# Mixture-of-experts layer on one core: the experts' outputs are added to the residual in DRAM by scattering transfers, with six weight buffers and experts taken from the groups in turn

## The chip, the cores and the metric

The kernel runs on one core of a Trainium2 chip. The metric is device time in microseconds (us), the median of several runs. Engines are named as in the profile: PE (matrix products), DVE (vector), ACT (scalar), POOL (GpSimd) and SP (which here only issues transfers).

## The reference: what is computed

One decoder layer on 1024 tokens of width 1024, all in float32. An attention part gives `x + attn_out`; this case turns on the second half:

```python
x = x + attn_out                              # the residual, "x2" in the kernel
h = rmsnorm(x)
grp  = argmax(h @ w_grp)                      # one of 4 groups of experts per token
top2 = top_k(h @ w_exp inside that group, 2)  # 2 of the 8 experts of the group
w_top = softmax(top2 values) * group_prob
for e in range(32):                           # each token uses 2 of the 32
    a, u = h @ w_e_gate[e], h @ w_e_up[e]     # 1024 -> 256
    out += (silu(a) * u * gate[:, e]) @ w_e_down[e]   # 256 -> 1024
out = rmsnorm(x + out)
```

## The kernel before

The program is straight-line code for each engine; engines meet only at semaphores, and the order on each engine is the order in which its code is written. Attention and output projection take the first 790 us. The last projection tile leaves the residual `x2` (8 blocks of 128 tokens by 1024, 512 KB each) in SBUF, while `h_d` (the normalised rows) goes to DRAM.

**Routing.** DVE works out for every token its two experts (`onehot`), its rank within each expert (`slf`), and the matrix `in_row`, which has a one where a token has row r of its expert's tile. PE multiplies it with the tokens' numbers; the result, `ids`, lists for each expert the tokens of its 96 rows (CAP); rows without a token get a number out of range and are skipped by indirect transfers. Experts with more than 96 tokens overflow into two further tiles that are always run (SURE), and into a loop after them that this input never enters. DVE also works out `slot`, the row of the expert outputs that belongs to each token and choice, and `w12`, the two weights of each token.

**Expert stage.** 34 tiles (NB), one after the other. For tile n: POOL gathers the rows of `h_d` into `XG` (line 897), PE transposes them (2144), ACT and DVE copy them to `XT`, PE multiplies with `wgu` (gate and up, line 2153, 128 matmuls, called "up" below), DVE and ACT form the activation `aT` (1709 to 1716), PE multiplies with `wdn` (line 2161, "down"), and ACT and DVE copy the two halves of the product to `YO` (1160 and 1723), of which there are two buffers. ACT then issues a store of all 96 rows of `YO` to `Y_d` in DRAM (1163). PE's order is: up of n, transposes of n+1, down of n-1. SP loads the weights of tile n (lines 693, 694) into one of five buffers (RING) as soon as the down product of tile n-5 is done (`m_dn`). POOL gathers tile n once the transposes of tile n-2 are done (`m_tr`). The first five loads have conditions of their own; the fifth waits for `ids_ov`, the list of the overflow tiles.

**Last stage.** When all stores have landed, POOL gathers for every block of 128 tokens the two rows of each token from `Y_d` (16 indirect transfers, line 921, into `y1` and `y2`). DVE adds them to `x2` with the weights of `w12` (line 1775, two for each block), ACT squares and sums (1193), the inverse root is taken in batches of blocks (ACT 935 and 937, DVE 1760 to 1766), DVE scales (`k_final`, line 1769), and SP stores the block (749). Rows of `Y_d` that no tile writes are zeroed during the attention by SP (line 658, seven transfers).

Of the kernel before, what the change touches and what calls it, by code (L numbers as in the profile page):

```python
# [39 lines left out]
RING = 5  # L40
NTHR = (SEQ - 1) // CAP
NTILES = NE + MAX_OVF
NROWS = NTILES * CAP
# [157 lines left out]
def program(nc, a, out):  # L201
# [5 lines left out]
    with ctx:  # L207
# [40 lines left out]
        slot = small("slot", [P, 2, NT], u32)  # L248
# [58 lines left out]
        zrow = at("zrow", [P, D // 4], f32, ZE + 32 * KB)  # L307
# [16 lines left out]
        def ri(name, shape, dt=f32):  # L324
            n = 4
            for s in shape[1:]:
# [13 lines left out]
        in_tile = ri("in_tile", [P, 2, NT, OCOLS], f32r)  # L340
# [9 lines left out]
        in_row = at("in_row", [P, 2, NT, CAP], f32r, ZE + 24 * KB)  # L350
# [8 lines left out]
               for q, o in enumerate((ZE + 8 * KB, ZD, ZD + 24 * KB, ZB + 32 * KB, ZC))]  # L359
        wdn = [at(f"wdn{q}", [P, 2, D], f32, o)  # L360
               for q, o in enumerate((ZE, ZD + 16 * KB, ZD + 40 * KB, ZB + 48 * KB, ZC + 16 * KB))]

        y1 = at("y1", [P, NT, D], f32, ZD)
        y2 = at("y2", [P, NT, D], f32, ZD + 32 * KB)
        gfin = at("gfin", [P, D], f32, ZC)
# [10 lines left out]
        Y_d = nc.dram_tensor("Y_d", [NROWS, D], f32).ap()  # L376
# [65 lines left out]
        yz_st = sem("yz_st")  # L442
# [23 lines left out]
        xg_zero = sem("xg_zero")  # L466
# [19 lines left out]
        ovf_y = sem("ovf_y")  # L486

        k_in = [sem(f"k_in{t}") for t in range(NT)]
        k_acc = sem("k_acc")
# [11 lines left out]
        ZERO = 7  # L501
        ROUTES = ((0, 4, "0"), (4, 6, "1"), (6, 8, "2"))
        A_BATCH = ((0, 1), (1, 1), (2, 2), (4, 4))
        K_BATCH = ((0, 3), (3, 3), (6, 1), (7, 1))

        class Events:
# [8 lines left out]
            def did(self, name, ins, eng=None):  # L515
# [3 lines left out]
                if eng is not None:  # L519
# [9 lines left out]
                    + ["gs", "md", "tok0", "tok1", "sr", "r0", "in_row0", "in_row1", "ids", "vz", "cntb", "cmp", "v"]  # L529
                    + [f"s{k}" for k in (1, 2, 4, 8, 16)]  # L530
                    + ["exc", "eb", "ge", "geb", "rae", "rs", "p1", "sl", "r", "slot", "shf", "shi", "slo",
                       "in_tile", "in_tok0", "in_tok1", "ov_row0", "ov_row1", "gsum", "den0", "den", "w1", "w2",
                       "cj", "ej", "ejc", "nov", "info", "ids_ov"])
# [4 lines left out]
                              "fx6", "fx7", "rank", "cnt", "idt", "ido"])  # L538
# [13 lines left out]
        def _(sp_):  # L552
# [101 lines left out]
            def zero_rows(i):  # L654

                n0, n1 = (NB + (MAX_OVF - SURE) * j // ZERO for j in (i, i + 1))
                sp_.wait_ge(blk_zero, 3)
                sp_.dma_start(Y_d[n0 * CAP:n1 * CAP, :].rearrange("(p r) (q d) -> p (r q) d", p=CAP, q=4),
                              zrow[0:CAP].unsqueeze(1).broadcast_to([CAP, 4 * (n1 - n0), D // 4])).then_inc(yz_st, 16)

            stored = 0
            for f, x in enumerate(PLAN.full):
# [12 lines left out]
                if f in range(8, 8 + ZERO):  # L675
                    zero_rows(f - 8)
# [32 lines left out]
            with sp_.Fori(0, 3) as j:  # L709
                for p in range(2):  # L710
                    sp_.wait_ge(g_tr, 4 * j + (2 * p + 2))
                    sp_.dma_start(ot[:, p, :], O_d[ts(2 * j + (p + 2), P), :]).then_inc(o_in[p], 16)
                    sp_.wait_ge(x2_done, 4 * j + (2 * p + 2))
                    sp_.dma_start(xr[:, p, :], a["x"][ts(2 * j + (p + 2), P), :]).then_inc(r_in[p], 16)
                    h2_store(2 * j + p, p)
            for p in range(2):
                h2_store(6 + p, p)
# [3 lines left out]
            load_expert(1, 1)  # L721
            sp_.wait_ge(xg_in[0], 16)
            load_expert(2, 2)
# [11 lines left out]
            sp_.wait_ge(m_dn, NB - (NB - RING) % RING)  # L735
            sp_.dma_start(gfin[:], a["g_fin"]).then_inc(gfin_in, 16)
            sp_.wait_ge(m_dn, NB)
            n_ovf = sp_.value_load(info[0:1, 0:1], min_val=0, max_val=MAX_OVF - SURE)
            with sp_.Fori(0, MAX_OVF - SURE) as j:
                with sp_.If(j < n_ovf):  # L740
                    eid = sp_.value_load(info[0:1, bass.ds(j + 1 + SURE, 1)], min_val=0, max_val=NE - 1)
                    sp_.wait_ge(ovf_y, 16 * j + 1)
# [8 lines left out]
            for p in range(2):  # L751
                sp_.wait_ge(y_st[p], 16 * NB // 2 + 1)
# [3 lines left out]
        def _(pool):  # L756
            pool.sem_inc(m_tr, 2)
            nc.gpsimd.memset(ones[:], 1.0).then_inc(blk_zero, 1)
            nc.gpsimd.memset(zrow[:], 0.0).then_inc(blk_zero, 1)
# [30 lines left out]
            pool.wait_ge(blk_zero, 5)  # L790
# [95 lines left out]
            nc.gpsimd.memset(XG[0:CAP], 0.0).then_inc(xg_zero, 1)  # L886
            pool.wait_ge(xg_zero, 1)
# [4 lines left out]
            for n in range(NB):  # L892
# [4 lines left out]
                pool.indirect_dma_start(  # L897
                    out=XG[0:CAP, p, :], out_offset=None, in_=h2_d,
                    in_offset=bass.IndirectOffsetOnAxis(ap=ids[0:CAP, n:n + 1], axis=0),
                    bounds_check=SEQ - 1, oob_is_err=False).then_inc(xg_in[p], 16)  # L900
            pool.wait_ge(m_tr, 2 + NB)
            n_ovf = pool.value_load(info[0:1, 0:1], min_val=0, max_val=MAX_OVF - SURE)
            with pool.Fori(0, MAX_OVF - SURE) as j:
                with pool.If(j < n_ovf):
                    pool.wait_ge(ovf_y, 16 * j + 1)
                    nc.gpsimd.tensor_copy(out=idc[0:CAP, 0:1], in_=ids[0:CAP, bass.ds(j + NB, 1)]).then_inc(ovf_pool, 1)
                    pool.wait_ge(ovf_pool, j + 1)
# [5 lines left out]

            for p in range(2):
                pool.wait_ge(y_st[p], 16 * NB // 2 + 1)
            pool.wait_ge(yz_st, 16 * ZERO)
# [1390 lines left out]
```

## Time and profile before

| | |
|---|---|
| median of 3 runs | 1212.13 us (1211.62 to 1218.04) |
| span of the profiled execution | 1207.4 us, from its first to its last instruction |
| last routing and start of the first tile | about 790 to 814 us |
| expert stage, up of tile 0 to the end of the last down product | 814 to 1157.5 us |
| last stage | 1157.5 to 1207.4 us |

The profiled execution lists no time of its own beside its span; the span is 4.7 us under the median of the runs, which is what lies before the first and after the last instruction. All places below are in us from the start of the span. A "busy" PE is one with matmuls in flight.

### The profile page before, as it was taken

How to read it: one execution, taken by the hardware profiler on the slowest of the kernel's cores; microseconds unless marked ns; L12 is line 12 of the kernel's file. 1: busy time of each engine (PE TensorE's matmuls, PEld its weight loads, DVE VectorE, ACT ScalarE, POOL GpSimd, SP SyncE). 2: the span in 40 equal slices, each digit the busy share in tenths (PEclk: the TensorE clock that was granted, in tenths of full speed). 3: DMA queues.
4: the chain of work that ended last, by engine and by line, in shares of the span. 5: the costliest groups of instructions: out<-in, count | busy, mean ns of one | idle time of the engine just before them, and what ended most of it. 6: DMA issues, size and time to landing. Idle time of an engine off the chain costs nothing.

```text
span 1207.4 us, 29635 instructions
## 1 busy us (share of the span) xinstructions
PE 1099.9 (91%) x12090; PEld 898.5 (74%) x12090; DVE 596.5 (49%) x1584; ACT 381.1 (32%) x693; POOL 211.4 (18%) x460
## 2 busy tenths in 40 slices
PE   6999899999999999999999899959999999999930
PEld 5989788777788888888777688848777777776710
DVE  5341344224666666665685434474443433333338
ACT  6321112221555555544777122200111111111112
POOL 1030000000523332321484000010110000000031
PEclk9999999999999999999999899968999999999975
DMA  9020755371657887863421422169999999999656
GB/s 356 18 87 16 283 162 157 109 222 70 164 134 198 210 217 186 216 144 81 116 58 26 158 97 96 70 221 360 385 380 373 405 376 374 385 384 370 225 179 267
DMA packets 69431, 251.59 MB, mean 208 GB/s; under 512 B 22225, under 2 KB 30321, under 8 KB 59441
## 3 DMA queue, kind: packets, MB, share of 16 engines
q1 hardware_dynamic: 59376, 219.54, 54.3%
q0 software_dynamic: 6112, 16.79, 4.2%
q10 hardware_dynamic: 3808, 13.37, 2.9%
q8 instruction: 98, 1.61, 0.6%
q14 instruction: 37, 0.30, 0.1%
HBM read 205.34 MB, written 49.15 MB: 211 GB/s over the span
## 4 chain that ended last, share of the span: by engine, by line
PE 75%; DMA 10%; DVE 6%; issue 3%; POOL 2%; ACT 1%; SPq 1%; POOLq 0%; DVEq 0%; ACTq 0%
PE PS L2153 13%; PE PS L1829 12%; PE PS L2007 9%; PE PS L2161 8%; PE PS L2089 7%; PE PS L1818 6%; DMA wdn<-in_wdn 5%; PE PS L1985 4%; PE PS L1946 4%; PE PS L1986 3%; PE PS L2144 2%; DMA wst<-in_wt 1%; DMA k<-T_d 1%; PE PS L1864 1%; PE PS L1979 1%
## 5 line engine op out<-in xcount | busy, mean ns | idle before, releaser
L2153 PEld LDWEIGHTS PS<-XT,wgu 128*64 128x64 f32 x4352 | 185.7, 140 | 33.6 <-issue 32.3
L1090 ACT ACTIVATE pt<-PS,cst 128x512 f32<-128x512 f32 (+3 forms) x288 | 167.2, 650 | 108.5 <-PE PS L1986 82.6
L2153 PE MATMUL PS<-XT,wgu 128*64 128x96 f32 x4352 | 192.2, 250 | 7.6 <-issue 5.1
L1398 DVE CUSTOM_DVE_ANT_0 junkm<-PS,cst 128x512 f32<-128x512 f32 (+3 forms) x276 | 133.5, 531 | 77.5 <-PE PS L1946 75.4
L2007 PEld LDWEIGHTS PS<-V,pt 128*64 128x64 f32 x3840 | 121.7, 138 | 22.5 <-issue 10.4
L2007 PE MATMUL PS<-V,pt 128*64 128x65 f32 x3840 | 137.4, 225 | 0.1
L2161 PE MATMUL PS<-wdn,aT 128*96 128x512 f32 x272 | 122.7, 593 | 1.0 <-DVE YO L1723 0.9
L1829 PE MATMUL PS<-hTh,wth 128*128 128x512 f32 x256 | 102.7, 401 | 4.5 <-DVE wtl L1245 4.5
L1829 PE MATMUL PS<-hTh,wtl 128*128 128x512 f32 x256 | 100.6, 393 | 0.0
L1829 PE MATMUL PS<-hTl,wth 128*128 128x512 f32 x256 | 100.3, 392 | 0.0
L1709 DVE TENSOR_SCALAR ge<-PS 128x192 f32<-128x192 f32 x34 | 12.2, 358 | 164.3 <-PE PS L2153 164.3
L823 POOL TENSOR_SCALAR_AFFINE_SELECT pt<-pt 128x128 f32<-128x128 f32 x224 | 64.2, 292 | 163.2 <-ACT pt L1090 120.8
L897 POOL DMA_INDIRECT XG<-h_d,ids x34 | 32.7, 963 | 296.7 <-PE PS L2144 283.2
L2161 PEld LDWEIGHTS PS<-wdn,aT 128*96 128x96 f32 x272 | 41.7, 163 | 56.4 <-issue 56.3
L1946 PE MATMUL PS<-k,q 128*128 128x128 f32 (+3 forms) x324 | 79.9, 348 | 1.6 <-DMA k<-T_d 1.3
L1985 PE MATMUL PS<-q,k 128*128 128x512 f32 (+1 forms) x228 | 81.2, 370 | 0.0
L1986 PE MATMUL PS<-q,k 65*128 65x512 f32 (+1 forms) x240 | 76.4, 339 | 0.0
L1154 ACT ACTIVATE ge<-ge 128x192 f32<-128x192 f32 x34 | 12.3, 363 | 193.1 <-DVE ge L1709 193.1
L1946 PEld LDWEIGHTS PS<-k,q 128*128 128x128 f32 (+1 forms) x324 | 56.7, 191 | 10.1 <-DMA k<-T_d 1.9
L1829 PEld LDWEIGHTS PS<-hTh,wth 128*128 128x128 f32 x256 | 48.5, 190 | 15.7 <-DVE wtl L1245 5.1
L1829 PEld LDWEIGHTS PS<-hTl,wth 128*128 128x128 f32 x256 | 48.5, 190 | 10.8 <-issue 1.0
L988 ACT ACTIVATE thi<-PS,cst 128x512 fp32r<-128x512 f32 x32 | 21.8, 686 | 109.1 <-PE PS L1829 88.5
(275 smaller groups left out, 1654.8 us busy)
## 6 DMA issues: line engine op xcount, KB each, us to landing
wgu<-in_wgu SPq DMA_DIRECT2D x34, 2048.0 KB, 14.0
wdn<-in_wdn SPq DMA_DIRECT2D x34, 1024.0 KB, 23.7
q<-T_d SPq DMA_DIRECT2D x58, 256.0 KB, 4.3
k<-T_d SPq DMA_DIRECT2D x58, 256.0 KB, 5.4
Y_d<-YO ACTq DMA_DIRECT2D x34, 384.0 KB, 10.1
wst<-in_wt SPq DMA_DIRECT2D x16, 512.0 KB, 6.6
T_d<-thi SPq DMA_DIRECT2D x16, 512.0 KB, 2.6
T_d<-tlo SPq DMA_DIRECT2D x16, 512.0 KB, 3.9
```

The costliest lines, as they stand in the source:

```text
L823: ins = nc.gpsimd.affine_select(out=o, in_=o, compare_op=ALU.is_ge, fill=0.0, base=0, pattern=[[1, P]], channel_multiplier=-1)
L1090: ins = nc.scalar.activation(pt[:, (n + 2) % 6, 0:nt * P], PS[:, n % 3, 0:nt * P], ACT.Exp, scale=C("slopes", h, h + 1), bias=C("kb", w, w ...
L1398: V_.tensor_tensor_reduce(out=junk_[:, 0:L], in0=PS[:, bank, 0:L], in1=tab, scale=1.0, scalar=-3e38, op0=ALU.add, op1=ALU.max, accum_out=m ...
L1818: ins = mm(o, x[:, k, t * P:(t + 1) * P], wv[w][:, k, :], start=(k == 0 and x is hTh and w == 0), stop=(k == KC - 1 and w == 1))
L1829: ins = mm(PS[:, 2 * p + h, :], w[:, p, k * P:(k + 1) * P], x[:, k, h * 512:(h + 1) * 512], start=(k == 0 and w is wth and x is hTh), stop ...
L1946: ins = mm(PS[:, bank, 0:nk * P], q_[:, t * P:(t + 1) * P], k_[:, k0 * P:(k0 + nk) * P], start=True, stop=True)
L1985: mm(o, k1[:, j * P:(j + 1) * P], q1[:, q], start=True, stop=False)
L1986: ins = mm(o, k2[0:HD + 1, j * P:(j + 1) * P], q2[0:HD + 1, q], start=False, stop=True)
L2007: ins = mm(PS[h * HD:(h + 1) * HD, O_BANK[b % 2], (t % 4) * VW:(t % 4 + 1) * VW], pt[0:rows, (n + 2) % 6, q * P + h * HD:q * P + (h + 1) * ...
L2089: ins = mm(PS[:, 2 + h, :], x[:, t % 2, k, :], w[:, k, h * 512:(h + 1) * 512], start=(k == 0 and x is oth and w is woh), stop=(k == KC - 1 ...
L2153: ins = mm(PS[h * HD:(h + 1) * HD, 2 + p, f * CAP:(f + 1) * CAP], wgu[q][:, c, lo:lo + HD], XT[:, p, c, :], start=(c == 0 and f == 0), sto ...
L2161: ins = mm(PS[0:CAP, 5 + h, :], aT[:, p, c, :], wdn[q][:, c, h * 512:(h + 1) * 512], start=(c == 0), stop=(c == 1))
```

## The change

- `Y_d` and `slot` are gone. The residual goes to DRAM as it is made: SP stores each block of `x2` to `x2_d` (`x2_store`, 8 transfers of 512 KB between the other transfers of the projection). The seven zeroing transfers and the memset of `XG` are gone.
- The weight of each row of each tile (`wrow`) is worked out beside `ids`, by a second set of 16 small matmuls; DVE forms the weights (in two parts, `whl`, so that their products are exact) and the matrices `oh_w` before it. The overflow tiles' weights come out of the overflow product, which is three times as wide. `m_out` multiplies by `wrow` while it copies to `YO`.
- POOL issues, in place of ACT, an indirect transfer from `YO` to the token's rows of `x2_d` that adds (`compute_op=ALU.add`), one for each tile, behind the gather of the tile four later.
- Tiles are taken in the order `EXPERT`: one of each group in turn, so that four tiles in a row touch different tokens. The last two scatters, of the overflow tiles, each wait for the scatter before.
- Six weight buffers in place of five; the sixth lies where `x2` was. `in_row` moves there too, so DVE waits for the stores of `x2` before it writes it.
- The last stage: SP waits for all scatters, loads the 8 blocks of `x2_d` with plain transfers into `xf`, and squares, roots, scaling and stores follow in batches of 2, 3, 2 and 1 blocks.

```diff
-RING = 5
+RING = 6
+EXPERT = tuple(NE // 4 * (n % 4) + n // 4 for n in range(NE))
...
-K_BATCH = ((0, 3), (3, 3), (6, 1), (7, 1))
+K_BATCH = ((0, 2), (2, 3), (5, 2), (7, 1))
...
+            def x2_store(t):
+                sp_.wait_ge(x2_done, 2 * t + 2)
+                sp_.dma_start(x2_d[t * P:(t + 1) * P, :], x2[:, t, :]).then_inc(x2_st, 16)
...
             sp_.wait_ge(h_lg, 8)
-            load_expert(3, 3)
-            sp_.wait_ge(dve_did, DV.of("ids_ov"))
-            load_expert(4, 4)
+            load_expert(EXPERT[3], 3)
+            sp_.wait_ge(x2_st, 16 * NT)
+            sp_.wait_ge(pe_did, PEV.of("wrow"))
+            load_expert(EXPERT[4], 4)
+            sp_.wait_ge(dve_did, DV.of("wrow_ov"))
+            load_expert(EXPERT[5], 5)
+            sp_.dma_start(gfin[:], a["g_fin"]).then_inc(gfin_in, 16)
             for n in range(RING, NE):
                 sp_.wait_ge(m_dn, n - RING + 1)
-                load_expert(n, n % RING)
+                load_expert(EXPERT[n], n % RING)
...
-            sp_.wait_ge(ovf_y, 16 * n_ovf + 1)
+            for p in range(2):
+                sp_.wait_ge(y_st[p], 16 * NB // 2)
+            sp_.wait_ge(ovf_y, n_ovf + 1)
+            for t in range(NT):
+                sp_.dma_start(xf[:, t, :], x2_d[t * P:(t + 1) * P, :]).then_inc(k_in[t], 16)
             for t in range(NT):
                 sp_.wait_ge(k_out, t + 1)
-                sp_.dma_start(out[t * P:(t + 1) * P, :], y1[:, t, :]).then_inc(k_st, 16)
+                sp_.dma_start(out[t * P:(t + 1) * P, :], xf[:, t, :]).then_inc(k_st, 16)
...
+            def scatter(n):
+                p = n % 2
+                col = EXPERT[n] if n < NE else n
+                pool.wait_ge(m_y0, n + 2)
+                pool.wait_ge(m_y1, n + 2)
+                if n >= NE:
+                    pool.wait_ge(y_st[1 - p], 16 * ((n + 1) // 2))
+                pool.indirect_dma_start(
+                    out=x2_d, out_offset=bass.IndirectOffsetOnAxis(ap=ids[0:CAP, col:col + 1], axis=0),
+                    in_=YO[0:CAP, p, :], in_offset=None, bounds_check=SEQ - 1, oob_is_err=False,
+                    compute_op=ALU.add).then_inc(y_st[p], 16)
+
+            for n in range(NB):
+                gather(n)
+                if n == 4:
+                    pool.wait_ge(x2_st, 16 * NT)
+                if n >= 4:
+                    scatter(n - 4)
+            for n in range(NB - 4, NB):
+                scatter(n)
...
             def m_out(n):
                 p = n % 2
                 act.wait_ge(m_dn, n + 1)
-                act.wait_ge(y_st[p], 16 * (n // 2) + 1)
-                copy(YO[0:CAP, p, 0:512], PS[0:CAP, 5, :]).then_inc(m_y0, 1)
-                act.wait_ge(m_y0, n + 2)
-                act.wait_ge(m_y1, n + 2)
-                act.dma_start(Y_d[n * CAP:(n + 1) * CAP, :], YO[0:CAP, p, :]).then_inc(y_st[p], 16)
+                if n >= 2:
+                    act.wait_ge(y_st[p], 16 * (n // 2))
...
+                copy(YO[0:CAP, p, 0:512], PS[0:CAP, 5, :], scale=wrow[0:CAP, col:col + 1]).then_inc(m_y0, 1)
...
-            for t in range(NT):
-                dve.wait_ge(k_in[t], 32)
-                for k, y in enumerate((y1, y2)):
-                    V_.scalar_tensor_tensor(out=x2[:, t, :], in0=y[:, t, :], scalar=w12[:, k, t:t + 1],
-                                            in1=x2[:, t, :], op0=ALU.mult, op1=ALU.add).then_inc((link, k_acc)[k], 1)
...
+            for b, (t0, w) in enumerate(K_BATCH):
+                k_roots(b)
+                for t in range(t0, t0 + w):
+                    dve.wait_ge(k_in[t], 16)
+                    k_final(t)
```

The order of instructions changes at three places that matter. The first is DVE in the routing, between the one-hot rows (`in_row<-slf`) and the count of the tiles (`cntb`, `cmp`, `vt`). Before:

```order
L1559 TENSOR_TENSOR in_row<-slf,cst 128x768 x2
L1636 TENSOR_SCALAR ids<-PS 96x32
L1639 MEMSET vt 128x96
L1641 COPY cntb<-PS 128x32
L1559 TENSOR_TENSOR cmp_155<-cntb,cst 128x320
```

And after:

```order
L1586 TENSOR_TENSOR in_row<-slf,cst 128x768 x2
L1587 TENSOR_REDUCE s_167<-el 128x8
L1666 TENSOR_SCALAR s_167<-s_167 128x8
L1586 TENSOR_TENSOR s_167<-s_167 128x8
L1668 RECIPROCAL w_68<-s_167 128x8
L1586 TENSOR_TENSOR w_68<-w_68,s_167 128x8
L1670 CAST whl<-w_68 128x16
L1586 TENSOR_TENSOR whl<-w_68,whl 128x16
L1673 TENSOR_SCALAR ids<-PS 96x32
L1586 TENSOR_TENSOR oh_w<-onehot,whl 128x8x32 x4
L1679 MEMSET vt 128x96
L1681 COPY cntb<-PS 128x32
```

Seven small operations (the weights) now stand ahead of `ids`, and four of `oh_w` behind it. Five of the seven stood behind the copy of the first tile before.

The second place is DVE just ahead of the copy of the first tile (`XT<-PS`), at the end of the chain that places the tokens (`slf`, `shi`, `slo`). Before:

```order
L1560 TENSOR_REDUCE slf<-sel 128x16
L1660 TENSOR_SCALAR slot<-slf 128x16
L1662 TENSOR_SCALAR shi<-slf 128x16
L1664 TENSOR_SCALAR shi<-shi 128x16
L1665 SCALAR_TENSOR_TENSOR slo<-shi,slf 128x16
L1696 COPY XT<-PS 128x384
```

And after:

```order
L1587 TENSOR_REDUCE slf<-sel 128x16
L1700 TENSOR_SCALAR shi<-slf 128x16
L1702 TENSOR_SCALAR shi<-shi 128x16
L1703 SCALAR_TENSOR_TENSOR slo<-shi,slf 128x16
L1707 COPY wrow<-PS 96x32
L1586 TENSOR_TENSOR wrow<-wrow,PS 96x32
L1741 COPY XT<-PS 128x384
```

`slot` is gone and two operations of `wrow` have come in. Behind the copy, the read of `ids` for the overflow tiles moves from ahead of the first tile's activation to behind it.

The third place is POOL in the expert stage, with what each transfer waits for. Before:

```order
L779 TENSOR_TENSOR rstd<-rstd,nz 128x1 [waits rs_mid]
L886 MEMSET XG 96x2048 [waits g_mm]
L897 DMA XG<-h_d,ids 96x1024 [waits h_st1,h_st0,m_tr,dve_did,xg_zero]
L897 DMA XG<-h_d,ids 96x1024 [waits m_tr] x31
L897 DMA XG<-h_d,ids 96x1024 [waits dve_did,m_tr]
```

And after (`x_d` is `x2_d`, given whole):

```order
L906 DMA XG<-h_d,ids 96x1024 [waits h_st1,h_st0,m_tr,dve_did,g_mm]
L906 DMA XG<-h_d,ids 96x1024 [waits m_tr] x4
L918 DMA x_d<-YO,ids 1024x1024 [waits m_y1,m_y0,x2_st]
L906 DMA XG<-h_d,ids 96x1024 [waits m_tr]
L918 DMA x_d<-YO,ids 1024x1024 [waits m_y1,m_y0]
```

POOL's queue carried 34 gathers in this stage; it now carries a scatter behind each gather from the fifth on.

## Rows read from the trace of the kernel before

**Rows 1.** Windows of core 0: length, busy us, PEclk, DMA share, GB/s.

```profile
820.00:1130.00 310.00, 303.43 (x4513) 227.29 (x4510) 118.73 (x220) 44.11 (x92) 29.64 (x31) 0.99 1.00 379
...
1162.00:1186.00 24.00, 0.00 (x0) 0.00 (x0) 15.49 (x17) 6.25 (x12) 16.97 (x16) 0.50 0.91 325
```

**Rows 2.** Timeline of SP, weight loads: start, us, instruction.

```profile
838.96 0.33 SPq L693 DMA_DIRECT2D wgu<-in_wgu  x1
...
1022.87 0.33 SPq L693 DMA_DIRECT2D wgu<-in_wgu  x1
...
1115.06 0.33 SPq L693 DMA_DIRECT2D wgu<-in_wgu  x1
```

**Rows 3.** Timeline of PE, expert stage; in brackets idle time before, and its releaser.

```profile
1033.42 5.50 PE L2153 MATMUL PS<-XT,wgu 128*64 128x96 f32 x128 [0.90 <-DMA wdn<-in_wdn]
...
1098.77 0.55 PE L2153 MATMUL PS<-XT,wgu 128*64 128x96 f32 x8 [1.01 <-issue]
...
1109.41 1.23 PE L2153 MATMUL PS<-XT,wgu 128*64 128x96 f32 x25 [1.41 <-issue]
```

**Rows 4.** Page, part 6 and DMA view: KB each, median us from issue to landing.

```profile
wgu<-in_wgu SPq DMA_DIRECT2D x34, 2048.0 KB, 14.0
wdn<-in_wdn SPq DMA_DIRECT2D x34, 1024.0 KB, 23.7
...
Y_d<-YO ACTq DMA_DIRECT2D x34, 384.0 KB, 10.1
...
xr<-in_x SPq DMA_DIRECT2D x8, 512.0 KB, 3.3
...
XG<-h_d,ids POOLq DMA_INDIRECT x34, 10.4
```

**Rows 5.** Page, part 3: packets and MB of the queue of indirect transfers.

```profile
q0 software_dynamic: 6112, 16.79, 4.2%
```

**Rows 6.** Timeline of DVE, routing and start of the first tile.

```profile
799.23 0.88 DVE L1559 TENSOR_TENSOR oh_tok<-onehot,cst 128x256 fp32r<-128x256 f32 x2
...
805.46 0.19 DVE L1636 TENSOR_SCALAR ids<-PS 96x32 uint32<-96x32 f32 x1 [1.91 <-PE PS L2127]
...
813.40 0.56 DVE L1696 COPY XT<-PS 128x384 f32<-128x384 f32 x1
...
814.42 0.72 DVE L1559 TENSOR_TENSOR in_tile<-in_tile,cst 128x176 fp32r<-128x176 f32 x2
```

**Rows 7.** Timeline of PE, up products of tiles 0 and 1.

```profile
814.06 7.57 PE L2153 MATMUL PS<-XT,wgu 128*64 128x96 f32 x128 [1.07 <-ACT XT L930]
...
826.54 5.67 PE L2153 MATMUL PS<-XT,wgu 128*64 128x96 f32 x68 [2.72 <-issue]
```

**Rows 8.** Chain that ended last, in order of time: start, us, what.

```profile
806.69 4.71 DMA XG<-h_d,ids
...
1013.56 29.63 DMA wdn<-in_wdn
...
1158.29 2.99 DMA Y_d<-YO
```

**Rows 9.** Timeline of all engines from the last tile on.

```profile
1157.52 0.69 DVE L1723 COPY YO<-PS 96x512 f32<-96x512 f32 x1 [3.83 <-PE PS L2161]
...
1169.30 2.60 DVE L1775 SCALAR_TENSOR_TENSOR x<-y,w,x 128x1024 f32<-128x1024 f32 x2 [11.10 <-DMA y<-Y_d,slot]
...
1199.54 0.15 DVE L1760 TENSOR_SCALAR nv<-ssq 128x1 f32<-128x1 f32 x1
...
1200.49 3.68 DVE L1769 SCALAR_TENSOR_TENSOR y<-x,rstd,gfin 128x1024 f32<-128x1024 f32 x3
...
1171.94 1.06 ACT L1193 ACTIVATE junk<-x 128x1024 f32<-128x1024 f32 x1 [13.83 <-DVE x L1775]
...
1162.28 0.96 POOL L921 DMA_INDIRECT y<-Y_d,slot  x1 [39.38 <-DMA Y_d<-YO]
...
1182.81 1.01 POOL L921 DMA_INDIRECT y<-Y_d,slot  x1 [0.30 <-issue]
```

More of the change, by code:

```diff
@@ L349, in program @@
         assert _io[0] <= 25 * KB, _io[0]
-        in_row = at("in_row", [P, 2, NT, CAP], f32r, ZE + 24 * KB)
+        in_row = at("in_row", [P, 2, NT, CAP], f32r, ZB + 24 * KB)
+        oh_w = at("oh_w", [P, 2, NT, 2, NE], f32r, ZE + 28 * KB)
         XG = at("XG", [P, 2, D], f32, ZD + 48 * KB)
@@ L358, in program, with late @@
         wgu = [at(f"wgu{q}", [P, KC, 2 * DE], f32, o)
-               for q, o in enumerate((ZE + 8 * KB, ZD, ZD + 24 * KB, ZB + 32 * KB, ZC))]
+               for q, o in enumerate((ZE + 8 * KB, ZD, ZD + 24 * KB, ZB + 32 * KB, ZB, ZC))]
         wdn = [at(f"wdn{q}", [P, 2, D], f32, o)
[L361 to L365, printed above, removed]
+               for q, o in enumerate((ZE, ZD + 16 * KB, ZD + 40 * KB, ZB + 48 * KB, ZB + 16 * KB, ZC + 16 * KB))]
+        xf = at("xf", [P, NT, D], f32, ZD)
+        dead = (4 * COL["dist"][0] + 31) // 32 * 32
+        gfin = at("gfin", [P, D], f32, dead)
+        _do = [dead + 4 * D]
+        def late(name, shape, dt=f32):
+            n = 4
+            for s in shape[1:]:
+                n *= s
+            t = at(name, shape, dt, _do[0])
+            _do[0] += (n + 31) // 32 * 32
+            assert _do[0] <= 4 * COL["distc"][1]
+            return t
+        wrow, wdc = late("wrow", [P, NTILES + 1]), late("wdc", [P, 1])
+        whl = late("whl", [P, 2, 2, NT], f32r)
         junk3 = at("junk3", [P, D], f32, ZB + 60 * KB)
@@ L537, in program @@
         PEV = Events(pe_did, ["cum", "hk", "trk", "hv", "fx0", "ok", "trv", "fx1", "fx2", "ov", "fx3", "fx4", "fx5",
-                              "fx6", "fx7", "rank", "cnt", "idt", "ido"])
+                              "fx6", "fx7", "rank", "cnt", "idt", "wrow", "ido"])
         def flat(b, n=2):
@@ L890, in _, with gather @@
                 pool.wait_ge(h_st[p], 16 * NT // 2)
-            for n in range(NB):
+            def gather(n):
                 p = n % 2
+                col = EXPERT[n] if n < NE else n
                 pool.wait_ge(m_tr, n + 1)
@@ L1637, in _ @@
                                        op0=ALU.add))
+            for k in range(2):
+                for h in range(2):
+                    tt(f"oh_w{k}{h}", oh_w[:, k, :, h, :], onehot[:, k], bc(whl[:, h, k].bitcast(f32), NE), ALU.mult)
             D_("vz", V_.memset(vt[:], 0.0))
@@ L1659, in _ @@
             red("r", slf[:], sel[:], ALU.add)
-            D_("slot", V_.tensor_scalar(out=slot[:], in0=slf[:], scalar1=(CAP - 1) / 2, scalar2=None, op0=ALU.add))
             D_("shf", V_.tensor_scalar(out=shi[:], in0=slf[:], scalar1=1.0 / CAP, scalar2=ROUND, op0=ALU.mult,
@@ L1693, in overflow_ids @@
                                               scalar1=float(SEQ), scalar2=None, op0=ALU.add))
+                D_("wo_hi", V_.tensor_copy(out=wrow[0:CAP, NE:NTILES], in_=PS[0:CAP, 4, OCOLS:OCOLS + MAX_OVF]))
+                tt("wrow_ov", wrow[0:CAP, NE:NTILES], wrow[0:CAP, NE:NTILES],
+                   PS[0:CAP, 4, 2 * OCOLS:2 * OCOLS + MAX_OVF], ALU.add)
             def x_copy(p):
@@ L2129, in _ @@
             PEV.did("idt", ins)
+            for k in range(2):
+                pe_.wait_ge(dve_did, DV.of(f"oh_w{k}1"))
+                for t in range(NT):
+                    ins = mm(PS[0:CAP, 4, 64:64 + 2 * NE], in_row[:, k, t, :],
+                             oh_w[:, k, t].rearrange("p h e -> p (h e)"),
+                             start=(k == 0 and t == 0), stop=(k == 1 and t == NT - 1))
+            PEV.did("wrow", ins)
             def overflow_ids():
-                pe_.wait_ge(dve_did, DV.of("ids"))
+                pe_.wait_ge(dve_did, DV.of("wrow"))
                 for k in range(2):
```

182 lines of the change are left out of this document (84 added, 98 removed), and 3 rows, old and new, of the table DV.

## The prediction

> **What bounds the kernel now.** I read the windows first, then the timelines of SP and PE in the expert stage, then all engines after the last tile. From 820 to 1130 us PE has matmuls in flight for 303.4 of 310 us, and the DMA engines are busy for all of it, at 379 GB/s [rows 1]. Two resources are full at once, so it must be asked which one is late. SP's loads say so: each waits for the down product of an earlier tile, so their spacing is PE's period. From 838.96 to 1022.87 it is 19 periods of 9.68 us; over all 28 periods to 1115.06 it is 9.86 [rows 2]. PE runs at its own pace for some 20 tiles and then loses (9.86 - 9.68) x 28 = 5.1 us. PE's timeline shows where: the first wait for a `wdn` load stands at 1033.42, and two holes named "issue" (1.0 and 1.4 us) follow while the DMA engines are still full [rows 3]. That load took 29.6 us from its issue [rows 8], and five buffers allow just about that: three periods, 29.0 us.
>
> The transfers' own arithmetic agrees. One tile brings 2048 + 1024 KB of weights (3.146 MB) and stores 384 KB (0.393 MB) [rows 4]. The indirect queue moved 16.79 MB, half of it gathers of `h_d` and half the last stage's [rows 5], since both fetch 2048 rows of 4 KB: 0.247 MB for each tile. Together 3.786 MB, at 379 GB/s 9.99 us, against PE's 9.68. DMA loses 0.31 us a tile, and the lead that it has at tile 5 is used up at tile 22 (the wait at 1033.42): it was 17 x 0.31 = 5.3 us.
>
> After the last down product (1157.5) comes a tail of 49.9 us. The copy, the store (2.99) and POOL's start take it to 1162.3 [rows 8, 9]; then POOL issues 16 gathers until 1183.8, one every 1.25 us or slower; DVE's two additions for a block take 2.6 us; the last three scalings end at 1204.2 [rows 9]. DMA runs at 325 GB/s in this stretch [rows 1]: the 8.4 MB gathered, and POOL's issuing, both set the pace.
>
> **Part by part: the start.** The seven weight operations fit in the 1.91 us that DVE waits for PE ahead of `ids` [rows 6]; they are of the 0.2 us kind, 1.5 us together. So the first gather starts as before. The four `oh_w` operations cost what `oh_tok` costs, 0.44 each, 1.8 us; the two of `wrow` 0.4 us, less 0.2 for `slot`. DVE's chain to the copy at 813.40 has no other slack, so up of tile 0 starts 2.0 us later than 814.06 and ends at 823.7 [rows 6, 7]. The tables behind the copy grow by four operations of 0.36 [rows 6] and lose five small ones that moved: done before 823.7. But before, the overflow's `ids` stood ahead of the first activation, which so waited for the overflow product: 16 matmuls of some 0.1 us and the read, 1.7 us of the 4.9 between the end of up of tile 0 (821.63) and up of tile 1 (826.54) [rows 7]. That read is now behind the activation: 823.7 + 3.2 = 826.9. Cost of the start: **+0.4 us**. The wait for the stores of `x2` costs nothing: the last is issued with the last `x2` block at about 789 and an unloaded 512 KB transfer lands in 3.3 us [rows 4], ten before `in_row` is written. The extra 16 matmuls lie under the first gather's 4.71 us [rows 8].
>
> **The attention and the projection** lose 7.3 MB of zeroing and gain 4.2 MB of stores, both where DMA is far from full and PE sets the pace. Nothing either way; if the zeroing did delay something, the gain is below 1 us.
>
> **The expert stage.** The copies to `YO` multiply now; a DVE operation on PSUM of 512 elements costs the same either way. ACT no longer issues the store; it had time. What counts is the transfer. Taken away: 0.393 MB each tile. Added: 0.247 MB (only rows with tokens) that must be read from DRAM, added and written. The trace has no such transfer. Lower bound: it costs as a gather of the same rows, 3.640 MB, 9.60 us a tile, so DMA gains 0.08 a tile and never becomes late. Upper bound: I take four times that (read, read, add, write, none overlapped), 4.38 MB, 11.56 us. I take twice: a row fetched as the gather fetches it, and stored as the store does, 3.887 MB, 10.26 us a tile. That loses 0.58 a tile over 28 tiles, 16.2 us, of which the lead of 5.3 and another 1.7 cover 7: the fifth load no longer waits for `ids_ov` and fills a gap. DMA is then late by **+9.2 us** at the last tile, and PE loses that in place of its present 5.1: **-5.1**. Six buffers cannot change this: they let loads queue earlier, but the DMA engines are already always busy, so the loads land no earlier.
>
> The trace shows nothing on the price of adding. The Trainium skill (Collectives: The Full Stack, "The bandwidth ceiling") states that an add in the DMA datapath costs no cycles of its own but needs two source reads on one ring, which halved the rate measured there. No run here shows it yet. By it the result would be the 1200 us below; by the gather's price alone, 1191.
>
> Late scatters: POOL starts one about 5.1 us after the transposes whose end also released the gather; its `YO` buffer is needed 17.7 us later. Under load gathers and stores land in 10.4 and 10.1 us [rows 4], so there is cover unless a scatter takes 1.7 times a gather.
>
> **The tail.** With E = 1157.5: the last copy is done at E + 0.7. The scatter of tile 32 left at about E - 2.9 and lands, like an unloaded gather, in 4.7 us [rows 8], E + 1.8, up to 1.5 later with the addition. Scatter 33 waits for it, starts 0.9 later, lands at E + 7.4 to E + 10: SP loads at **E + 9**. Block 0 lands 3.3 later [rows 4], one each 1.38 us (0.524 MB at 379) behind it. ACT squares in 1.06 plus 0.2; DVE takes 1.23 for each scaling and 0.95 for each of four batches of roots [rows 9], 13.6 us from E + 9 + 6.6, with 0.6 of idle time: last scaling at +20.8, and 3.2 from there to the end as before. The 8.4 MB in and out need 22.1 + 3 us at 379 GB/s, the same within 1. End at E + 33, where it was E + 49.9: **-16.9 us**. If the add is slow or the loop of the overflow part, which now stands behind the scatters on ACT and DVE, is not hidden by the loads, up to 3.5 of it is lost.
>
> **Sum:** 1207.4 + 0.4 - 5.1 + 9.2 - 16.9 = 1195.0; with the 4.7 between span and median, **1200 us**.
>
> **Rivals.**
> - *The addition is cheap* (up to 1.5 gathers, 9.93 us a tile: 7 us lost over 28 tiles, all covered). PE never waits: 1207.4 + 0.4 - 5.1 - 16.9 + 4.7 = **1190.5 us**. For it: only rows with tokens move, and DRAM reads and writes may overlap. Against: DMA engines are at their limit. Chance 0.28.
> - *The addition is dear, and the result slower.* From three gathers' cost on (10.91 a tile, 34.4 - 7 = 27.4 us late) the tail's gain and the 5.1 are eaten and 6 more. At four: 11.56, 45.6 us late, **1236 us**. For it: no spare DMA time at all. Against: the share of scatters in the bytes is small. Chance 0.15.
> - *POOL's one queue holds up gathers and scatters.* If the two need 12 us a tile in their queue, 2.3 x 31 = 71 us come in: **1271 us**. Against: the last stage pushed 16 gathers through the same queue at full rate [rows 1, 9]. Chance 0.04.
> - *Gains and losses cancel:* between 2.6 and 3 gathers' cost, 21 to 27 us late, 1206 to 1218, taken as **1212**. Chance 0.10.
> - *The change doesn't shorten the tail as much*: loads wait for a late chain of scatters and the loops; half the gain, about **1205**. Chance 0.06.
>
> **How the numbers follow.** The forecast of twice a gather's cost has 0.37 and gives 1200. Its own range is 1194 to 1206. The range 1187 to 1216 leaves out the two slow rivals (0.19). A difference below 0.5%, 6 us, can't be told from none. Faster: 0.28 + 0.37 + 0.06 = 0.71; same 0.10; slower 0.19.
>
> **What would show it.** Up of tile 1 near 827. The loads' spacing: 9.68 to the end if the add is cheap, 9.68 and then 10.2 to 10.3 if it costs two, and above 10.9 if the slow rival holds; the mean time from a scatter's issue to landing beside the gather's. Six buffers with a full DMA should leave the landing times of `wdn` longer, not shorter. In the tail, SP's first load 9 us after the last down product, and no 16 indirect transfers. The prediction is wrong if the price of the add lies outside one and a half to two and a half gathers, or if PE waits for something other than `wdn`.

## The result, and the profile after

The changed kernel takes 1227.12 us (median of 5 runs, 1220.78 to 1229.16); the kernel before, run beside it, 1215.51 us. Ratio 1.0092, 95% interval 1.0063 to 1.0121: slower by 0.9%. The profiled run took 1224.38 us with a span of 1222.6, which is 15.2 us over the span before. (An execution is about 1.8 us longer than its span in every run listed here. The other 2.9 of the 4.7 us between span and median before came from a profiled execution that was faster than the median; here the two differ by 4.5 us, so that the sum of the prediction isn't touched by it.)

Cut at the points that the prediction used, the start of up of tile 1 and the end of the last down product:

| part | before | after | difference | predicted |
|---|---|---|---|---|
| to up of tile 1 | 826.5 | 828.1 | +1.5 | +0.4 |
| from there to the end of the last down product | 330.9 | 359.0 | +28.1 | +4.1 |
| tail | 49.9 | 35.5 | -14.4 | -16.9 |

The tail gave nearly all that was promised; the expert stage took back twice as much. The rows behind it, first from the engines' timelines of the changed kernel (they answer to [rows 7, 9]):

```profile
828.07 5.50 PE L2199 MATMUL PS<-XT,wgu 128*64 128x96 f32 x128 [1.05 <-ACT XT L959]
...
1183.42 3.65 PE L2207 MATMUL PS<-wdn,aT 128*96 128x512 f32 x8 [0.93 <-DVE YO L1770]
...
1190.15 1.40 POOL L918 DMA_INDIRECT x_d<-YO,ids  x1 [4.64 <-DMA x_d<-YO,ids]
...
1197.71 3.84 SPq L759 DMA_DIRECT2D xf<-x_d  x8
...
1218.26 1.28 DVE L1820 SCALAR_TENSOR_TENSOR xf<-xf,rstd,gfin 128x1024 f32<-128x1024 f32 x1
```

The window of the stage (length, busy us of PE, PEld, DVE, ACT and POOL, PEclk, DMA share, GB/s), against [rows 1]:

```profile
840.00:1130.00 290.00, 268.68 (x3839) 199.21 (x3834) 103.98 (x188) 40.79 (x80) 64.97 (x54) 0.97 0.98 340
```

The group of PE's up products says what it waited for (busy us, mean ns, idle before, with tiles 0 and 1 in it):

```profile
L2199 PE MATMUL PS<-XT,wgu 128*64 128x96 f32 x4352 | 198.8, 254 | 25.2 <-DMA wdn<-in_wdn 14.7 <-issue 9.3 <-ACT XT L959 1.1
```

The DMA view, against [rows 4, 5]: the indirect queue (packets, MB, share of 16 engines) and the issues (KB, median us to landing):

```profile
q0 software_dynamic: 7616, 16.80, 5.8%
...
wgu<-in_wgu SPq DMA_DIRECT2D x34, 2048.0 KB, 17.2
wdn<-in_wdn SPq DMA_DIRECT2D x34, 1024.0 KB, 41.0
...
XG<-h_d,ids POOLq DMA_INDIRECT x34, 10.7
x_d<-YO,ids POOLq DMA_INDIRECT x34, 11.8
```

And the chain that ended last, in order of time:

```profile
889.44 38.65 DMA wdn<-in_wdn
...
940.00 45.87 DMA wdn<-in_wdn
...
997.81 44.24 DMA wdn<-in_wdn
...
1052.33 44.90 DMA wdn<-in_wdn
...
1108.55 43.70 DMA wdn<-in_wdn
```

PE waits for `wdn`, as foretold, but the loads take some 44 us in place of 29.6 [rows 8]. And something doesn't fit the prediction's picture of a full pool of DMA engines: bytes fell (3.64 MB a tile in place of 3.79), the rate fell too, from 379 to 340 GB/s, and the mean share of busy engines is 0.98. A gather or a scatter still lands in 11 to 12 us. One mean over 16 engines can't show why a load is so late.

The 28.1 us are not all idle time. Between the cuts of the table PE has no matmul in flight for 24.4 us, where it was 4.7 (+19.7), and its matmuls fill 334.6 us where they filled 326.2 (+8.4). The last section says where the second part comes from.

The trace keeps every landing apart: a load of two transfers has 32, two for each of the 16 DMA engines. An analysis of these records (not a view of the profile) gives, for the weights of tile n, the first, the median and the last landing:

```
load   before                   changed kernel           changed, rows spread
 5     847.1 / 850.2 /  855.1   843.6 / 848.3 /  855.4   (a record is missing)
13     925.9 / 932.8 /  939.1   915.9 / 934.4 /  951.2   922.4 / 926.7 /  932.5
21    1002.6 /1011.9 / 1021.9  1004.9 /1014.5 / 1042.0  1000.3 /1011.6 / 1018.2
25    1041.5 /1050.4 / 1062.7  1049.0 /1059.1 / 1084.9  1043.0 /1054.1 / 1062.9
33    1123.2 /1127.1 / 1140.1  1138.8 /1145.6 / 1168.8  1121.5 /1134.0 / 1140.6
```

In the changed kernel, load 25 has sixteen landings between 1049.0 and 1053.2 and sixteen between 1065.0 and 1084.9: half of the engines are 12 to 36 us behind the rest, and PE waits for the last one. (I read the first sixteen as eight engines with both transfers, and not as all engines with the first: eight lie within 1049.0 to 1050.7 and eight within 1051.5 to 1053.2.)

**Theory.** Suppose that row r of a tile always goes to the same engine (six rows an engine), and a tile's tokens fill its rows from 0 up. Counted from the reference's inputs, the 32 experts have 30 to 154 tokens, so rows 0 to 5 hold a token in all 34 tiles (204 rows) and rows 90 to 95 in few:

```
tokens in rows 0-5, 6-11, ... 90-95, summed over the 34 tiles
204 199 198 198 198 192 181 162 132 115 92 66 48 30 19 14     mean 128
```

Gathers and scatters skip empty rows, so both load the first engines most, and the weights, spread evenly, land when the fullest engine is done. Before, the stores moved all 96 rows and were even. Call this **U**. Its rivals: **P**, the pool of the prediction, with the add simply dearer than thought (from the pace alone, 10.8 us a tile, one would say 2.8 gathers); and **Q**, that the second transfer of each tile in POOL's queue is what delays.

### The profile page after: what moved, and what is told of

Same layout as the page of the kernel before. It is cut to its first block, busy times and chain, and to the rows that moved or that the text cites. A ratio compares the mean times of both kernels' runs of the same rounds, so it can differ in the third digit from the quotient of the medians.

```text
span 1222.6 us, 29632 instructions
## 1 busy us (share of the span) xinstructions
PE 1112.5 (91%) x12106; PEld 907.2 (74%) x12106; DVE 581.6 (48%) x1582; ACT 384.1 (31%) x693; POOL 242.2 (20%) x476
## 4 chain that ended last, share of the span: by engine, by line
PE 64%; DMA 23%; DVE 5%; issue 4%; SPq 2%; ACT 2%; POOL 1%; DVEq 0%; POOLq 0%; ACTq 0%
DMA wdn<-in_wdn 18%; PE PS L1866 12%; PE PS L2044 9%; PE PS L2126 7%; PE PS L2199 7%; PE PS L1855 5%; PE PS L2022 4%; PE PS L2207 4%; PE PS L1983 4%; PE PS L2023 3%; DMA wst<-in_wt 1%; DMA k<-T_d 1%; PE PS L1901 1%; PE PS L2190 1%; PE PS L2016 1%
## 5 line engine op out<-in xcount | busy, mean ns | idle before, releaser
L2199 PEld LDWEIGHTS PS<-XT,wgu 128*64 128x64 f32 x4352 | 192.0, 143 | 52.0 <-issue 50.8
L2199 PE MATMUL PS<-XT,wgu 128*64 128x96 f32 x4352 | 198.8, 254 | 25.2 <-DMA wdn<-in_wdn 14.7
L1182 ACT ACTIVATE ge<-ge 128x192 f32<-128x192 f32 x34 | 12.4, 363 | 213.4 <-DVE ge L1754 213.4
L918 POOL DMA_INDIRECT x_d<-YO,ids x34 | 48.8, 1435 | 136.1 <-DVE YO L1770 131.5
L1016 ACT ACTIVATE thi<-PS,cst 128x512 fp32r<-128x512 f32 x32 | 21.8, 686 | 113.5 <-PE PS L1866 91.5
```

The source lines that it names most:

```text
L2199: ins = mm(PS[h * HD:(h + 1) * HD, 2 + p, f * CAP:(f + 1) * CAP], wgu[q][:, c, lo:lo + HD], XT[:, p, c, :], start=(c == 0 and f == 0), sto ...
```

## The experiments

Ratios are to the kernel before, run beside each. "Stage" is the table's second line, in the profiled run.

| run | median us | ratio (95%) | stage | tail |
|---|---|---|---|---|
| before | 1215.51 | | 330.9 | 49.9 |
| changed | 1227.12 | 1.0092 (1.0063-1.0121) | 359.0 | 35.5 |
| e1 rows spread | 1196.62 | 0.9880 (0.9857-0.9904) | 331.6 | 35.3 |
| e2 no add | 1201.52 | 0.9932 (0.9910-0.9954) | 338.0 | 34.5 |
| e3 small store | 1191.06 | 0.9839 (0.9815-0.9863) | 325.6 | 34.6 |
| e4 five buffers | 1224.39 | 1.0113 (1.0088-1.0138) | 362.1 | 35.2 |
| e5 full store | 1199.98 | 0.9880 (0.9852-0.9907) | 335.7 | 34.3 |
| e6 spread, no add | 1198.28 | 0.9892 (0.9854-0.9930) | 331.9 | 34.9 |
| e7 rows mirrored | 1226.39 | 1.0097 (1.0065-1.0128) | 360.4 | 34.7 |
| e8 spread, five buffers | 1195.38 | 0.9866 (0.9838-0.9893) | 333.4 | 34.8 |
| e9 before, stores on six engines | 1232.64 | 1.0162 (1.0139-1.0185) | 350.9 | 52.2 |
| e10 before, gathers spread | 1213.91 | 1.0016 (0.9998-1.0035) | 331.2 | 50.5 |
| e11 the same, all rows right | 1211.80 | 0.9993 (0.9979-1.0007) | 333.5 | 51.7 |

**e1, spread rows.** Row 6j + i of a tile takes the token of rank 16i + j, so that every block of six rows holds its share. Two tables of constants; no instruction changes.

```diff
-    put("iota", np.arange(CAP))
+    put("iota", np.arange(CAP) % 6 * 16 + np.arange(CAP) // 6)
-    put("rows", np.arange(CAP) - (CAP - 1) / 2)
+    put("rows", np.arange(CAP) % 6 * 16 + np.arange(CAP) // 6 - (CAP - 1) / 2)
```

> The changed kernel with one thing altered: the rank of a token in its expert maps to row 6 x (rank mod 16) + rank / 16 of the tile in place of row = rank, so that the 64 tokens of an average tile stand 4 in each block of 6 rows and not 6 in the first 11 blocks. Theory U (the 16 DMA engines each serve one block of 6 rows of an indirect transfer; the low blocks are always full, so the engines that serve them carry nearly all gathered and scattered rows, and a weight load is only complete when the most loaded engine is): the last landing of a load falls back behind the median one by far less than the 15 to 25 us in the changed kernel, PE loses about 8 in place of 35 us in the expert stage, time near 1200 us, about 27 below the changed kernel. Theory P (the added transfers are dear as such, whatever rows they take; the sum of their time on the engines is what counts): no change, 1222 to 1230 us. Theory Q (POOL's queue or the scatters' latency hold PE up): no change either.

Measured 1196.62, in ratio some 26 us under the changed kernel (0.0212 of 1215), with the same bytes, transfers and additions. That refutes P and Q as the cause. Spreading also parts rows that stood next to each other, but the packets of the indirect queue cost the same in both (mean 262 ns here, 263 in the changed kernel), so this isn't what helps. The window and the landing of `wdn`:

```profile
840.00:1130.00 290.00, 283.81 (x4210) 210.07 (x4207) 112.82 (x203) 44.60 (x87) 71.58 (x59) 1.00 1.02 360
```

```profile
wdn<-in_wdn SPq DMA_DIRECT2D x34, 1024.0 KB, 25.3
```

PE is busy for 283.8 of 290 us, where it was 268.7, at a granted clock of 1.00 where it was 0.97, and `wdn` lands in 25.3 us in place of 41.0.

**e2, no addition; e3, a small store.** e2 scatters without adding (the output holds the last write of a row). e3 stores 48 KB to a scratch tensor in place of the scatter (the experts' sum is left out).

```diff
# e2
-                    in_=YO[0:CAP, p, :], in_offset=None, bounds_check=SEQ - 1, oob_is_err=False,
-                    compute_op=ALU.add).then_inc(y_st[p], 16)
+                    in_=YO[0:CAP, p, :], in_offset=None, bounds_check=SEQ - 1, oob_is_err=False).then_inc(y_st[p], 16)
# e3
-                pool.indirect_dma_start(out=x2_d, ...)
+                pool.dma_start(Y_d[n * CAP:(n + 1) * CAP, 0:128], YO[0:CAP, p, 0:128]).then_inc(y_st[p], 16)
```

> The changed kernel, with the scatters writing and not adding (what is left out: the sum, so each token's row ends as the last write). One scattered row of 4 KB costs an engine 327 ns with the add and a gathered one 198. Both theories expect a gain: theory U from the most loaded engine, 204 rows x 0.13 us = 26 us less there, but PE then still waits for it, so 1205 to 1212 us. Theory P, by the mean of 128 rows, 17 us less: 1208 to 1212 us. If the add itself is not what makes it slow (theory Q), the time stays within 5 us of the changed kernel.

> The changed kernel, with each scatter replaced by a plain store of 48 KB from the same buffer by the same engine (what is left out: the experts' outputs never reach the residual). All theories that put the loss on the scatters' bytes expect PE to run at 9.68 us a tile to the end: about 35 us less in the expert stage and some 5 less in the tail, 1187 to 1193 us. If PE still waits for weights, the loss is in the other parts (six buffers, the order of the experts, the loads' conditions).

e3 shows the floor: PE is nearly alone in setting the pace (288.17 of 290 us), stage 325.6. In us, e3 is where all theories had it, and e2 came out 4 us below the lower edge of U's band. But the kernel before was itself 5 us faster beside these runs (1210.28); by the ratios e2 would be 1207.2 beside 1215.51, inside U's band and 1 us below P's, and e3 1195.9, 3 us above its own. So the level of e2 doesn't decide between U and P. The uneven load without the addition costs 12.4 us of stage over the floor of e3, with it 33.4: this loss takes both, an uneven load and a row that costs more.

**e4, five buffers.**

```diff
-RING = 6
+RING = 5
-            load_expert(EXPERT[5], 5)
```

> The changed kernel with five weight buffers in place of six. Theory U and theory P: the slowest DMA engine is never without work in either, so within 5 us of the changed kernel. Rival: the sixth buffer buys time, and five make it slower by 8 us or more; or the sixth lets the engines drift apart and five are faster.

1.0113 against 1.0092, intervals overlapping: the sixth buffer bought nothing that can be measured.

**e5, a full store.** POOL issues a plain store of all 96 rows in place of the scatter (the experts' sum is left out).

```diff
-                pool.indirect_dma_start(out=x2_d, ...)
+                pool.dma_start(Y_d[n * CAP:(n + 1) * CAP, :], YO[0:CAP, p, :])
```

> The changed kernel with POOL issuing, in place of each scatter with addition, a plain store of all 96 rows (0.393 MB, more bytes than the scatter's 0.247) to a scratch tensor; the output then lacks the experts' sum. Uneven engines: the store's rows are spread evenly over the 16 engines, so only the gathers are uneven, as before the change. The stage loses what it lost before (about 5 us) and the tail is the new one: 1195 to 1200 us. If what costs is that a second transfer of each tile stands in POOL's queue, or the bytes taken together, this one is no faster than the changed kernel without addition (1201.5) and may reach 1215 to 1225.

It moves more bytes than e2 (0.393 MB a tile against 0.247), from the same queue, and its stage is 2 us shorter (in ratio 0.9880 against 0.9932, the intervals don't overlap); 1199.98 us is at the upper edge of what U gave:

```profile
840.00:1130.00 290.00, 279.98 (x4165) 207.45 (x4163) 111.07 (x201) 43.75 (x85) 43.34 (x58) 1.00 1.00 376
```

Bytes are not the currency: 376 GB/s here and 340 in the changed kernel, with PE busier here.

**e6, spread rows and no addition** (e1 and e2 together).

> The changed kernel with spread rows and plain scatters (no addition; the output then holds the last write only). Uneven engines: with both the price and the unevenness gone, 3.640 MB a tile lie below PE's pace on every engine, PE is never late, and the time is that of the run with tiny stores, 1189 to 1194 us. If the addition's price and the unevenness were one effect counted twice, it stays near the spread run's 1196.6.

Missed: 1198.28 (four runs, 1194.15 to 1205.24), not to be told from e1. `wdn` does land earlier, in 19.8 us, and no wait for it is left; but PE still has 6.6 us of holes named "issue", where e3 has 1.8. The last section comes back to them. For the add this means that with even engines its price doesn't show beyond the noise: the stage takes 331.9 us without it and 331.6 with it (e1). With uneven engines it is 338.0 (e2) and 359.0: unevenness costs 6 us without the addition and 27 with it.

**e7, mirrored rows.** Row 95 - r takes the token of rank r.

```diff
+    put("iota", CAP - 1 - np.arange(CAP))
+    put("rows", (CAP - 1) / 2 - np.arange(CAP))
```

> The changed kernel, with a token of rank r put in row 95 - r of its tile, where it was row r: every block of six rows swaps its load with the block at the other end, and nothing else changes. The theory of the uneven engines says that it only matters how uneven the blocks are, not which ones are full: the same time as the changed kernel, 1220 to 1230 us, with as large a spread between the first and the last of the 16 landings of a weight load. A rival says that the order of the rows mattered for another reason in the run with spread rows (rows next to each other are slow, or the low partitions are): then this run has rows next to each other too, but at the other end; if the low partitions are special it falls to 1195 to 1210. A second rival, that any other order is as good as spread, gives 1197.

1226.39, as the changed kernel: neither the low rows nor a changed order matter by themselves, only how uneven the blocks are. Load 25 lands between 1057.9 and 1093.2.

**e8, spread rows and five buffers** (e1 and e4 together).

> The changed kernel with spread rows and five weight buffers in place of six, to see whether the sixth is worth anything once the engines carry even loads. A balanced engine needs about 10.3 us a tile against PE's 9.68 and so sets the pace with either number of buffers: within 3 us of the spread run with six buffers (1193 to 1200 us). If what was left of the unevenness was hidden by the sixth buffer, it is 1202 to 1212.

1195.38, as e1. The best two kernels of this study are e1 and e8, 1.2 to 1.3% under the kernel before and 2.1 to 2.2% under the changed one; they can't be told apart.

**e9 to e11, the kernel before with spread rows.** e9 uses e1's tables and puts the rows back in order in the store's address pattern; e10 and e11 leave the store plain and work out the rows of the last stage in six DVE operations.

```diff
# e9
-Y_d[n * CAP:(n + 1) * CAP, :], YO[0:CAP, p, :]
+Y_d[n * CAP:(n + 1) * CAP, :].rearrange("(j i) d -> i j d", i=6), YO[0:CAP, p, :]
# e11: slot = 96 tile + 6 rank - 95 floor(rank / 16)
+D_("sq1", V_.tensor_scalar(out=slf[:], in0=slo[:], scalar1=1.0 / 16, scalar2=2.5, ...))
...
```

> The kernel before, with the tokens of a tile spread over the rows as in the spread run, and the rows of each tile's store put back in order by its address pattern; bytes and instructions are the same. Uneven engines: its gathers are half of the uneven load, so the spread between landings (up to 20 us before) shrinks and with it PE's 5 us of waits; but the mean engine still needs 9.99 us a tile against PE's 9.68, so that 0 to 5 us are won: ratio to the kernel before 0.996 to 1.000. The pooled arithmetic of the prediction gives 1.000. If spread rows help by something that has nothing to do with the scatters, it gains as much as the spread run did against the changed kernel, some 25 us (0.98).

> The kernel before with its tokens spread over a tile's rows; the stores stay plain (all 96 rows, one after another), and the rows that the last stage fetches are worked out in six more small DVE operations (about 1 us, in a wait). Uneven engines: the gathers, the only uneven load of this kernel, become even, so the landings of one weight load lie closer than the 20 us of before, and PE wins back part of its 5 us of waits; the mean engine is still 0.3 us a tile behind PE. Ratio to the kernel before 0.996 to 1.000. The pooled arithmetic of the prediction: 1.000 to 1.001. If spread rows help by something that has nothing to do with what a scatter costs, it gains some 25 us (0.98).

> As the last run of the kernel before with spread rows, with the last stage now fetching the row in which each token stands (in the last two runs of this kind it fetched rows of other tokens, as many and of the same size). The same loads and the same number of operations, so the same time: ratio to the kernel before 0.998 to 1.004. The landings of one weight load lie within 6 us of each other, where they lay up to 20 us apart, and nothing is won by it, because before the change even the most loaded engine still landed in time for PE. If the wrong rows had hidden a gain, it shows here as 0.985 to 0.995.

In e9 and e10 I had inverted the permutation, so the last stage fetched rows of other tokens (the output is not the layer's); number and size of the transfers are right. e9 missed for another reason, and is the most telling of the three. Its pattern has an outer dimension of six, and of the 32 landings of load 25, twenty lie between 1049.2 and 1052.8 and twelve between 1068.0 and 1077.0: six of the 16 engines carried all stores. The Trainium skill (DMA: Bandwidth & Descriptors, "Why a DMA increments its semaphore by 16 and not by 1") says that a transfer runs on the largest number of engines, up to 16, that divides the outer dimension of both patterns. The trace agrees: twelve late landings are two for each of six engines, and the stores' queue has 340 packets fewer than before (3468 against 3808), ten for each of the 34 stores, as if six engines in place of 16 each closed it with a small packet. So an uneven load without any addition or second queue entry makes this stage 20 us longer, too.

e10 and e11 take the unevenness out of the kernel before: load 25 lands within 9.3 us in e11 (forecast: 6), where it took 21.2. It buys nothing, 0.9993 (0.9979 to 1.0007). Before the change PE lost only 1.3 us to late `wdn`, so the fullest engine was not late enough to matter.

## Why the prediction was wrong

**The arithmetic of one pool (the step that failed).** "Together 3.786 MB, at 379 GB/s 9.99 us" and "3.887 MB, 10.26 us a tile" divide all bytes by one rate, as if every engine carried the mean. In their place, time per engine, from the packets' own times (window 840 to 1120, an analysis of the packet records):

```
mean ns of a packet    gather row  store/scatter row     16 KB of wgu   8 KB of wdn
before                    198         166 (store)             687           335
changed                 263 for both; half of them at 327       705           343
e2 (no add)             183 for both, median 159              717           343
```

An engine carries eight packets each of `wgu` and `wdn` a tile. The fullest has 204/34 = 6.0 rows of the indirect transfers a tile, the mean engine 3.76; with spread rows, by the same count, the fullest has 141/34 = 4.15. Beside the sum, the measured pace of the last landing:

```
                       us a tile, fullest engine                     pace, from loads
before           8 x 1.022 + 6 x 0.166 + 6 x 0.198        = 10.4     10.2 (5 to 33)
changed          8 x 1.048 + 6 x (0.198 + 0.327)          = 11.5     11.2 (5 to 33)
e2               8 x 1.060 + 12 x 0.183                   = 10.7     10.5 (5 to 33)
e1               8 x 1.021 + 4.15 x 2 x 0.262             = 10.3     10.4 (13 to 33)
e9               8 x 1.004 + 16 x 0.166 + 3.76 x 0.204    = 11.5     11.1 (5 to 33)
```

The sums hold within 3%. For the mean engine the changed kernel's sum is 8 x 1.048 + 3.76 x 0.525 = 10.4, close to the 10.26 of the prediction: the pool had the mean right, but each load waits for the fullest engine, with 11.5. Which engine serves which rows is not in the records; that it goes by blocks of six is inferred from the counts and from e1, e7 and e9. The store of before cost every engine 1.0 us a tile; the scatter costs the fullest 6 x 0.327 = 2.0 and the emptiest almost nothing. The "+9.2" and the "-5.1", +4.1 together, measured +28.1, of which +19.7 is idle time of PE and +8.4 longer matmul time at a lower granted clock. What of the 8.4 would be left at the full clock isn't shown: with the loads setting the pace, a faster PE could simply wait longer.

**The price of the addition** lay in the range that the prediction gave (one and a half to two and a half gathers): half of the changed kernel's indirect packets took 327 ns, which I take for the added rows, 1.65 of the gather's mean of 198 and twice the 159 at which half of e2's packets stand. The sum for "twice" was made for even engines, and that kernel exists: e1 at 0.988 of 1212.13 is 1197.6, against the 1200 forecast. That it is so near is in part luck: in e1's span the start is 1.6 us and the tail 2.2 us over the forecast, the stage 3.4 us under it. The Trainium skill (Collectives: The Full Stack, "The bandwidth ceiling") has the add needing two source reads and the rate halved; on the factor the trace agrees, 327 against 159 ns, while the two reads show in no row here.

**What would show it.** I had written that a period above 10.9 would mean an add of three gathers' cost. The loads' spacing was 10.8 over all, 10.4 up to load 20 and 11.4 behind it, and the inference would have been wrong: the test couldn't tell a dear row from an unevenly placed one. The rival "dear addition" thus had nearly the right pace for a reason that isn't so. "PE waits for `wdn`" and "landings of `wdn` longer" held.

**PE's 5.1 us of waits before** (the term -5.1) were read as weights that come late. Between the cuts of the table PE idles for 4.7 us in the kernel before, and only 1.3 of it end with `wdn`. e11 has no unevenness and no wait for `wdn`, and idles for 6.6 us; e6, which moves fewer bytes than the kernel before, for 7.5. Only e3, with the fewest bytes, has less, 2.8. Its stage is 5.3 us shorter than before, but 3.4 of that is matmul time: in the kernel before, up of tile 1 still ran at the lower granted clock (0.50 from 826 to 832 us), in e3 at 1.00. So this term was not to be had by landing weights earlier. What is left of the idle time is for the most part named "issue"; the last section has what can be said of it.

**Six buffers change nothing**: right (e4, e8). **POOL's one queue** as the bound: excluded by e1. **The start** was off by 1.1 us; over all runs here up of tile 1 began between 824.3 and 832.6 us, so that this can't be judged.

**Slips in the rivals' sums.** 21 us late gives 1190.5 + 21 = 1211.5 and not the 1206 of the range for "cancel". The 71 us of POOL's queue were put on top of 1200, which already has 9.2 us of DMA lateness in it; on 1190.5 it would be 1262. Neither changes the forecast.

**The tail**: -14.4 for -16.9. With E = 1187.1, scatter 33 started at E + 3.1, and SP's first load came at E + 10.6 where I had E + 9: the scatter took up to 7.6 us to land. The last scaling ended 21.8 us behind that load, not 20.8. The mechanism held; the size was 2.5 us off.

Together: (28.1 - 4.1) + (1.5 - 0.4) + (16.9 - 14.4) = 27.6 us, which is the span of 1222.6 against the 1195.0 forecast.

## What to carry to other kernels

When a wait ends with a transfer, ask for the fullest DMA engine and not for the mean: an indirect transfer that skips rows loaded the engines by how the rows were filled, as far as these runs can show, and each evenly spread load behind it landed with the last engine. If rows are filled from the top, interleave them; it costs two tables of constants here and was worth 26 us, more than the tail gained (14.4). Where the engines have slack for it, as before the change, the same balancing is worth nothing.

## What I had not expected of the hardware

**The landings of one load spread over some 30 us** (35.3 us for load 13, 37.1 for load 21, 30.0 for load 33), while the mean share stays at 0.98 and hides it. With a plain rearranged store, six of 16 engines did all the work (e9).

**Waits cost PE its clock as well.** In the changed kernel's stage the granted clock is at the lower of its two levels (1.2 in place of 2.4 GHz) for 20.5 us, in five stretches, and in each case PE had waited for 2.0 to 3.5 us just before or was still waiting; it has no other waits that long. e1, e3, e6 and e8 have no wait of 2 us in the stage, and none of these stretches. One of them, from the windows (PEclk is the third number from the end):

```profile
1050.00:1060.00 10.00, 6.53 (x63) 5.12 (x63) 2.07 (x5) 0.68 (x1) 1.70 (x2) 0.72 0.95 326
```

The 128 matmuls that begin at 1055.40 in it, behind a wait of 3.47 us for `wdn`, took 8.28 us, where the same group takes 5.50 at the full clock (at 828.07, above). Against e1 the stage has 17.3 us more idle time and 10.2 us more matmul time. A wait of 2.2 us in e5 was followed by no such stretch.

**The "issue" holes of PE coincide with transfers of instructions.** The profile lists a queue of that name, whose packets it counts in the time of the same 16 engines:

```profile
q8 instruction: 98, 1.61, 0.6%
```

That is 16 KB a packet, one every 8.7 us in this stage of e6 (37 packets that end between 831.9 and 1145.6). In e6, PE's timeline has:

```profile
880.23 1.65 PE L2198 MATMUL PS<-XT,wgu 128*64 128x96 f32 x34 [1.15 <-issue]
940.45 0.55 PE L2198 MATMUL PS<-XT,wgu 128*64 128x96 f32 x8 [0.80 <-issue]
950.53 1.23 PE L2198 MATMUL PS<-XT,wgu 128*64 128x96 f32 x25 [0.84 <-issue]
1029.26 1.56 PE L2198 MATMUL PS<-XT,wgu 128*64 128x96 f32 x33 [0.86 <-issue]
1099.75 1.21 PE L2198 MATMUL PS<-XT,wgu 128*64 128x96 f32 x24 [1.95 <-issue]
```

Packets of that queue ended at 878.9, 939.0, 949.1, 1028.0 and 1098.3, each 1.3 to 1.5 us before PE went on, and 9.2 to 11.0 us behind the packet before, where the mean is 8.7. The holes of the kernel before at 1098.77 and 1109.41 [rows 3] follow packets that ended at 1097.4 and 1107.9. So a full DMA seems to cost PE some microseconds by late instructions. This is read from coincidence; no run here changed the instruction transfers alone, and it stays an argument.
